# Differential attention with two PSUM banks that swap roles, and a new order of maxima, low parts and rotations

## The diff under test

The two banks 6 and 7 swap roles from tile to tile by a table made ahead. The first group of transposes is issued ahead of the next tile's scores and the second right behind them, the first unit then runs seven of its eight steps in one piece, and where there is one unit the values use the bank of the transposes. VectorE takes both maxima of the next tile ahead of the low part of the second group, and makes the low part of the third group after the next tile's combination. The rotation of q and of k is cut into halves at different tiles, and the third silu comes ahead of the previous head's gating.

```diff
+def df_banks(h, y, x):
+    units, turned, out = [y, x, y, x], [], []
+    for t, of in enumerate(df_steps(0, h)[1:]):
+        two, pv = len(of) > 1, t % 2 or t == LT
+        units += [x, y][:len(of)]
+        turned.append(y)
+        out.append(x if two else y)
+        if not (two and pv):
+            x, y = y, x
+    return units, turned, out, x, y
...
 # TensorE, probs_t
                         if g == 0:
                             pe.wait_ge(S.df_p, n9 + t + 1)
-                        if t or g:
+                        else:
                             pe.wait_ge(S.df_ptc, g0 + 3 * t + g)
...
 # TensorE, start of a head
                     values_to_rows(n, v, 0, 1)
-                    if h:
-                        pe.wait_ge(S.df_ptc, g0)
                     unit(z, 0)
...
 # TensorE, a tile
                     for t, units in enumerate(steps[1:]):
-                        if t + 1 < TILES:
+                        if t:
+
+                            pe.wait_ge(*unit_evac(*steps[t][-1 if DF_TURN_BANK[h][t] == DF_TURN_BANK[h][t - 1] else 0]))
+                        probs_t(t, 0)
+                        if t < LT:
                             scores(t + 1)
-                        if t and len(steps[t]) > 1:
-                            pe.wait_ge(*unit_evac(*steps[t][1]))
-                        probs_t(t, 0)
-                        if t and (t - 1) % 2:
+                            probs_t(t, 1)
+                        if t and t % 2 == 0:
                             pe.wait_ge(S.df_o, o0 + t // 2)
                         if t < LT:
-                            unit(*units[0], 0, 3)
-                            probs_t(t, 1)
-                            unit(*units[0], 3, 7)
+                            unit(*units[0], 0, 7)
                             probs_t(t, 2)
                             unit(*units[0], 7, KT)
                         else:
                             unit(*units[0])
                         pe.wait_ge(S.df_ptc, g0 + (3 * (t + 1) if t < LT else 3 * LT + 1))
                         if len(units) > 1:
                             unit(*units[1])
                         if t % 2 or t == LT:
-                            pe.wait_ge(*unit_evac(*units[0]))
+                            if len(units) > 1:
+                                pe.wait_ge(*unit_evac(*units[0]))
                             values(t // 2)
...
 # ScalarE, a tile
                         highs(t, 0)
                         if t < LT:
+                            highs(t, 1)
                             exps(t + 1, 0)
-                            highs(t, 1)
                             exps(t + 1, 1)
                             highs(t, 2)
...
 # VectorE
-                def rotated(x):
+                def rotated(x, half):
 
                     dve.drain()
-                    v.stream_shuffle(xr[:, 0:TL], x[:, 0:TL], [(i + 16) % 32 for i in range(32)])
-                    dve.drain()
-                    v.tensor_tensor(xr[:, 0:TL], xr[:, 0:TL], sinT[:], ALU.mult)
-                    v.tensor_tensor(xc[:, 0:TL], x[:, 0:TL], cosT[:], ALU.mult)
-                    dve.drain()
-                    v.tensor_tensor(x[:, 0:TL], xc[:, 0:TL], xr[:, 0:TL], ALU.add).then_inc(S.rope_done, 1)
+                    if half == 0:
+                        v.stream_shuffle(xr[:, 0:TL], x[:, 0:TL], [(i + 16) % 32 for i in range(32)])
+                        dve.drain()
+                        v.tensor_tensor(xr[:, 0:TL], xr[:, 0:TL], sinT[:], ALU.mult)
+                    else:
+                        v.tensor_tensor(xc[:, 0:TL], x[:, 0:TL], cosT[:], ALU.mult)
+                        dve.drain()
+                        v.tensor_tensor(x[:, 0:TL], xc[:, 0:TL], xr[:, 0:TL], ALU.add).then_inc(S.rope_done, 1)
...
                     combined(0)
+                    silu_unit(z, 2)
                     if h:
                         gated_head(u - 1)
-                    silu_unit(z, 2)
-                    turns = {2: ("q", qraw), 6 if h == 0 else 4: ("k", kraw)} if h + 1 < HEADS else {}
+                    turns = {1: ("q", 0), 2: ("q", 1), 4: ("k", 0), 6: ("k", 1)} if h + 1 < HEADS else {}
                     for t in range(TILES):
                         if t < LT:
+                            lows(t, 0)
                             maxes(t + 1, 0)
-                            lows(t, 0)
                             maxes(t + 1, 1)
                             lows(t, 1)
-                            lows(t, 2)
                             scaled_e2(t + 1)
                             combined(t + 1)
+                            lows(t, 2)
                         else:
                             lows(t, 0)
```

More of the change, by code:

```diff
@@ L120, in df_steps, with df_tables @@
     return steps
+def df_banks(h, y, x):
[8 more added lines that the diff above has]
+    return units, turned, out, x, y
+def df_tables():
+    units, turned, out, x, y = {}, {}, {}, 7, 6
+    for h in range(HEADS):
+        units[h], turned[h], out[h], x, y = df_banks(h, y, x)
+    return units, turned, out
+DF_UNIT_BANK, DF_TURN_BANK, DF_OUT_BANK = df_tables()
 def unit_banks():
@@ L134, in unit_banks @@
                 else:
-                    order += [(z, n, (6, 7, 6)[n]) for n in range(NC)]
-                    for units in df_steps(l, p):
-                        order += [(c, n, 7 - i) for i, (c, n) in enumerate(units)]
+                    units = [(z, n) for n in range(NC)] + sum(df_steps(l, p), [])
+                    order += [(c, n, bank) for (c, n), bank in zip(units, DF_UNIT_BANK[p])]
             last = {}
@@ L840, in probs_t @@
                         for j, kt in enumerate(tiles):
-                            x = nc.tensor.transpose(ps[:, 6, j * P:(j + 1) * P], e1[:, t % 2, kt * P:(kt + 1) * P], ident[:])
+                            x = nc.tensor.transpose(ps[:, DF_TURN_BANK[h][t], j * P:(j + 1) * P], e1[:, t % 2, kt * P:(kt + 1) * P], ident[:])
                         x.then_inc(S.df_pt, 1)
@@ L849, in values @@
                             for a, b in ((vhi, aTh), (vlo, aTh), (vhi, aTl)):
-                                x = mm(ps[:, 7, 0:w], a[:, vtile, :], b[:, j, 0:w],
+                                x = mm(ps[:, DF_OUT_BANK[h][min(2 * pair + 1, LT)], 0:w], a[:, vtile, :], b[:, j, 0:w],
                                        start=(j == 0 and a is vhi and b is aTh),
@@ L1179, in highs @@
                         fn(aTh[:, 4 * g:4 * g + w, (t % 2) * P:(t % 2 + 1) * P],
-                           ps[:, 6, 0:w * P].rearrange("p (t n) -> p t n", n=P), ACT.Copy).then_inc(S.df_pth, 1)
+                           ps[:, DF_TURN_BANK[h][t], 0:w * P].rearrange("p (t n) -> p t n", n=P), ACT.Copy
+                           ).then_inc(S.df_pth, 1)
                     cached_high(n)
@@ L1462, in _ @@
                     dve.wait_ge(*unit_evac((r, l, "df", 0), NC - 1))
-                    rotated(x)
+                    rotated(x, 0)
+                    rotated(x, 1)
                 for h in range(HEADS):
@@ L1495, in lows @@
                         at = (slice(None), slice(4 * g, 4 * g + w), slice((t % 2) * P, (t % 2 + 1) * P))
-                        v.tensor_tensor(aTl[at], ps[:, 6, 0:w * P].rearrange("p (t n) -> p t n", n=P),
+                        v.tensor_tensor(aTl[at], ps[:, DF_TURN_BANK[h][t], 0:w * P].rearrange("p (t n) -> p t n", n=P),
                                         aTh[at].bitcast(F32), ALU.subtract).then_inc(S.df_ptc, 1)
@@ L1503, in out_pair @@
                             dve.wait_ge(S.o_store, 16 * n)
-                        v.tensor_copy(obuf[:, 2 * P * pair:2 * P * pair + w], ps[:, 7, 0:w]).then_inc(S.df_o, 1)
+                        v.tensor_copy(obuf[:, 2 * P * pair:2 * P * pair + w], ps[:, DF_OUT_BANK[h][min(2 * pair + 1, LT)], 0:w]
+                                      ).then_inc(S.df_o, 1)
                     value_low(n, 0, 1)
@@ L1534, in _ @@
                         if t in turns:
-                            r, x = turns[t]
+                            r, half = turns[t]
                             dve.wait_ge(*unit_evac((r, l, "df", h + 1), NC - 1))
-                            rotated(x)
+                            rotated(qraw if r == "q" else kraw, half)
                 normed_head((l + 1) * HEADS - 1)
```

## The program it belongs to

```python
def diff_attention(q, k, v, lam, subln_g, lam_init):      # 4 heads, two 64-dim maps, 128-dim values
    def block(qb):                                         # 128 queries
        s = jnp.einsum('bhqmd,bhkmd->bhmqk', qb, k).astype(F32) * scale
        p = jax.nn.softmax(s, axis=-1)
        a = (p[:, :, 0] - lam * p[:, :, 1]).astype(v.dtype)
        return jnp.einsum('bhqk,bhkd->bhqd', a, v)
    o = map_query_blocks(block, q)
    return rmsnorm(o, subln_g) * (1.0 - lam_init)
...
    qd = apply_axial_rope(diff_qk_heads(d_q), tables)
    kd = apply_axial_rope(diff_qk_heads(d_k), tables)
    k_all = jnp.concatenate([kd, k_ctx], axis=2)           # 1024 latent keys and 128 of context
    o_d = from_heads(diff_attention(qd, k_all, v_all, lam, diff_subln_g[l], lam_init))
    y = merge_branches(g, (o_na, o_f, o_d), (na_z, f_z, d_z), w_branch[l], w_out[l])
```

## The kernel as it stood

| | |
|---|---|
| median of 3 runs | 3277.64 us (3276.34 to 3281.8) |
| profiled execution | 3277.75 us, span 3276.0 us |
| TensorE busy | 3014.3 us (92% of the span) |
| VectorE, ScalarE, GpSimd busy | 1234.4, 1059.6, 751.4 us |
| granted TensorE clock, mean | 0.969 |
| chain that ended last | TensorE 78%, VectorE 8% |
| stretch 910 to 1035 us (in the changed stage of the first layer) | TensorE busy 116.15 of 125 us, VectorE 70.89, ScalarE 54.76, clock 1.00 |

### Its profile

The page is one execution under the profiler, slowest core; times in us unless marked ns, Lnnn a source line. Parts: engine busy times, 40 slices in busy tenths (PEclk is TensorE's granted clock), DMA queues, the critical chain, the costliest instruction groups (busy, mean ns, idle before and its releaser), DMA issues.

```text
span 3276.0 us, 43366 instructions
## 1 busy us (share of the span) xinstructions
PE 3014.3 (92%) x18348; PEld 2834.6 (87%) x18348; DVE 1234.4 (38%) x2030; ACT 1059.6 (32%) x1865; POOL 751.4 (23%) x332
## 2 busy tenths in 40 slices
PE   7899999899999999799979999988999999996996
PEld 2899999799888889799978999987998888886996
DVE  2434432114545654121233434321155556433222
ACT  2333332213444444211133333322133444432112
POOL 2322221122112121024423222202121121201540
PEclk9899999999999999799989999999999999998998
DMA  6311223012111111454222221220211111115432
GB/s 236 133 50 56 64 63 98 17 57 64 35 43 44 42 47 57 145 191 154 92 92 91 73 70 40 63 83 13 89 37 36 43 57 29 55 42 178 148 98 90
DMA packets 251281, 255.06 MB, mean 78 GB/s; under 512 B 8400, under 2 KB 217808, under 8 KB 249808
## 3 DMA queue, kind: packets, MB, share of 16 engines
q1 hardware_dynamic: 251088, 252.29, 23.8%
HBM read 193.54 MB, written 58.72 MB: 77 GB/s over the span
## 4 chain that ended last, share of the span: by engine, by line
PE 78%; DVE 8%; DMA 5%; ACT 4%; POOL 2%; issue 2%; DVEq 1%; SPq 1%; POOLq 0%; ACTq 0%
PE ps L601 38%; PE ps L584 19%; PE ps L639 5%; PE ps L850 3%; PE ps L737 3%; PE ps L841 2%; PE ps L790 2%; DMA wraw<-w_branch 2%; PE ps L725 2%; POOL wlo L1605 2%; DMA oraw<-outs_dram 1%; PE ps L666 1%; PE ps L625 1%; PE ps L656 1%; DVE e L1489 1%
## 5 line engine op out<-in xcount | busy, mean ns | idle before, releaser
L601 PE MATMUL ps<-hhi,whi 128*128 128x384 f32 x2592 | 910.5, 351 | 34.9 <-POOL wlo L1605 15.4
L1605 POOL TENSOR_TENSOR wlo<-wraw,whi 128x1024 fp32r<-128x1024 f32 (+1 forms) x200 | 445.2, 2227 | 2043.8 <-ACT whi L932 2043.8
L601 PE MATMUL ps<-hhi,wlo 128*128 128x384 f32 x2592 | 874.6, 337 | 0.0
L601 PE MATMUL ps<-hlo,whi 128*128 128x384 f32 x2592 | 874.2, 337 | 0.0
L601 PEld LDWEIGHTS ps<-hhi,whi 128*128 128x128 f32 x2592 | 491.8, 190 | 64.1 <-DVE aTl L1496 25.1
L601 PEld LDWEIGHTS ps<-hlo,whi 128*128 128x128 f32 x2592 | 491.9, 190 | 0.8
L601 PEld LDWEIGHTS ps<-hhi,wlo 128*128 128x128 f32 x2592 | 490.6, 189 | 0.0
L932 ACT ACTIVATE whi<-wraw 128x1024 fp32r<-128x1024 f32 (+1 forms) x200 | 186.7, 934 | 275.1 <-PE ps L584 155.3
L1472 DVE TENSOR_REDUCE stat<-ps 128x1 f32<-128x1152 f32 x144 | 177.0, 1233 | 131.8 <-PE ps L639 131.8
L584 PE MATMUL ps<-hhi,whi 128*128 128x384 f32 x768 | 176.9, 338 | 16.5 <-SPq L349 5.2
L584 PE MATMUL ps<-omh,whi 128*128 128x384 f32 x576 | 140.2, 353 | 55.0 <-POOL wlo L1605 54.7
(11 more groups left out here) (172 smaller groups left out, 4621.6 us busy)
## 6 DMA issues: line engine op xcount, KB each, us to landing
wraw<-w_in SPq DMA_DIRECT2D x128, 512.0 KB, 4.9
gates_dram<-gst SPq DMA_DIRECT2D x48, 576.0 KB, 3.3
gth<-gates_dram SPq DMA_DIRECT2D x48, 576.0 KB, 5.2
oraw<-outs_dram SPq DMA_DIRECT2D x24, 576.0 KB, 4.9
wmod<-w_mod SPq DMA_DIRECT2D x6, 2048.0 KB, 20.2
wraw<-w_mod SPq DMA_DIRECT2D x24, 512.0 KB, 4.0
wraw<-w_branch SPq DMA_DIRECT2D x48, 256.0 KB, 3.6
bias<-rpb SPq DMA_DIRECT2D x8, 1280.0 KB, 7.5
```

The source lines that it names most:

```text
L601: x = mm(ps[:, bank, 0:CH], a[:, s % 2, k, :], b[:, k, n * CH:(n + 1) * CH], start=(k == 0 and a is whi and b is hhi), stop=(k == KT - 1 a ...
L1605: g_.tensor_tensor(wlo[:, s % 2, 0:kt, :], wraw[:, n % 2, 0:kt, :], whi[:, s % 2, 0:kt, :].bitcast(F32), ALU.subtract).then_inc(S.w_lo, 1)
```

## A guess before measuring

The prediction took TensorE, almost without gaps in the differential-attention stage, to set the time as work plus waits. About 112 us of added waits less some 55 us back gave about 60 us slower: 3338 us, range 3305 to 3375.

## Measured

The edit cost 2.2% of the run time.

| | before | after |
|---|---|---|
| median time, us | 3279.52 (3276.34 to 3281.8, 4 runs) | 3350.85 (3349.09 to 3357.2, 4 runs) |
| ratio to before, 95% interval | | 1.0222 (1.0204 to 1.0239): slower |
| span of the profiled execution, us | 3276.0 | 3347.3 |

What follows compares the result with a forecast made beforehand.

Steps and rivals of the forecast that it cites:

- The length of the new chain: Differential attention, scores' end to late low part: 7.0 us against 5.0 us of TensorE work, about 112 us waiting in 56 tiles.
- The strongest way to the other side: Back-to-back maxima start exponentials earlier; TensorE waits only 0.5 us, cost about 28 us, time about 3250 us; faster: chance 0.09.
- What the change gives back: TensorE waits removed in differential attention over two layers: some 55 us, small waits included.
- the waits of the transposes for low parts: Ahead of the transposes, 17.6 us in one layer, mostly behind a whole rotation; split halves leave perhaps a third.
- The silu's wait: TensorE's wait for the third silu behind the previous head's gating, 7.3 us per layer, is removed.
- the evacuation's: With the values in the other bank, the wait for the gate's evacuation, about 7 us per layer, goes.
- The 0.2 us at the second units: TensorE's wait after the third transpose group, about 0.2 us at most tiles, also goes.
- TensorE's busy time: In the differential-attention stage the change leaves TensorE's work alone and only moves its waits.

## Review

### Why the prediction was right, and where a term was off

The prediction of 3338 us (3305 to 3375) forecast a slower kernel; 3350.85 us was measured against 3279.52 before. The main cause is the one it named: the low part of the third transpose group now stands behind the next tile's combined probabilities, and TensorE has to wait for it before the second unit, or before the values. With that one line put back the changed kernel took 3243.0 us, 107.8 less; with that one line moved in the kernel before, nothing else changed, it took 3373.0 instead of 3276.2 us.

**The length of the new chain.** The prediction counted 7.0 us from the end of the scores to the late low part and 5.0 us of work for TensorE, so 2 us of waiting in 56 tiles, 112 us. The changed kernel's chain is 6.9 us. The waits are 94.6 us at 52 second units and 16.9 us at 12 products with the values, 111.5 us in all: almost all of it in the 56 tiles counted, about 2.0 us each, and 0.17 us in each of the other eight. The kernel before had 8.6 us here, so the term's net is 103 us of waiting. What the chain consists of is shown by taking pieces out and putting one in: without the combination (1.42 us) ahead of the low part, these waits were 26.4 us and the time 3249.1 us; with 0.60 us of another low part put between the two maxima, they were 147.9 us and the time 3416.2 us.

**The strongest way to the other side** was that maxima in a row start the exponentials so early that only 0.5 us of waiting is left. The maxima do shorten the chain: separating them again made the kernel 65.3 us slower. But the sum already held them back to back, and the second exponential, the scaling and the combination remain.

**What the change gives back** was mis-sized. The prediction counted some 55 us, though the terms it named add up to more: two thirds of 35 us at the transposes, 15 us for the silu and 14 us for the evacuation are 52 us, and 0.2 us at 56 tiles would make it 63. The failing step is this term of the sum: the waits of the transposes for low parts, of which a whole rotation's share was to fall to a third. The table has TensorE's waits over the whole execution, in us ("low part 3" is that of the third transpose group).

| TensorE waits, us | before | after | after, low part 3 early |
|---|---|---|---|
| second units, for a low part | 8.6 | 94.6 | 8.8 |
| values, for a low part | none listed | 16.9 | 2.0 |
| transposes, for a low part | 22.9 | 22.2 | 33.7 |
| scores, for the third silu | 12.7 | none | none |
| values, for the gate's or v's evacuation | 16.2 | none | none |
| sum | 60.4 | 133.7 | 44.5 |
| time | 3279.5 and 3276.2 | 3350.9 | 3243.0 |

The silu's wait (12.7 us) and the evacuation's (16.2 us) went as forecast. The transposes' did not: 22.9 to 22.2 us. So 29.6 us came back, not 55, and 103 less 29.6 is 73 us, beside 71.3 measured. The prediction's 17.6 us a layer at the transposes was also not all to be had: it is a row of weight loads, and the matmuls themselves waited 11.5 us a layer. The 0.2 us at the second units stayed as well (8.6 and, with the low part early, 8.8 us). In time, the change without its late low part gave back 33.2 us.

In the first layer the rotation did shrink: six waits of 1.64 to 3.19 us before; after, the first half of a rotation costs 1.55 or 1.56 us three times. But new waits filled the place. The second group's transposes now stand right behind the next tile's scores and need the first low part at once. Where that low part is late, because ScalarE copies a weight block ahead of the first group's high part or a rotation half is still running on VectorE, TensorE waits. One of each from the timeline of the changed kernel, with the idle time in brackets:

```profile
971.05 1.05 ACT L954 ACTIVATE whi<-wraw 128x1024 fp32r<-128x1024 f32 x1
...
972.00 0.59 ACT L1201 ACTIVATE aTh<-ps 128x512 fp32r<-128x512 f32 x1
...
972.62 0.69 DVE L1522 TENSOR_TENSOR aTl<-ps,aTh 128x512 fp32r<-128x512 f32 x1 [8.07 <-ACT aTh L1201]
...
973.37 0.65 PE L864 MATMUL ps<-ident,e 128*128 128x128 f32 x4 [0.44 <-DVE aTl L1522]
...
991.59 0.66 PE L864 MATMUL ps<-ident,e 128*128 128x128 f32 x4 [1.55 <-DVE aTl L1522]
```

In the first pair of steps the weight copy (1.05 us) delays high part and low part, and TensorE loses 0.44 us; the last line is a rotation half's. The split was not run alone, so how much of it pays is open.

**What the waits do not account for.** That the waits alone come so near to the 71.3 us is chance: beside them two parts of TensorE's busy time, which the prediction held unchanged, almost cancel. The waits are read from profiled executions, so their spans are compared here. Putting the low part back took 89.2 us off the listed waits and 102.5 us off the span (3347.3 to 3244.8), and TensorE's busy time fell by 15.6 us, from 3017.5 to 3001.9, at the same number of instructions. In the kernel before, the late low part alone added 79.4 us of listed waits, 97.5 us of span and 17.3 us of busy time. This part is the clock: in its chain the changed kernel has ten whole units of 6.00 to 6.04 us, each right after a wait for the late low part, where the others take up to 4.5 us. Ten times some 1.55 us is 15.5 us, an estimate that comes to the 15.6. In three of the ten the granted clock was read right behind the wait: 0.56, 0.62 and 0.53. With the late low part alone there are nine, and in the kernel before, or with the low part put back, none. The granted clock in the stage's two layers was 0.99 and 0.98 with the late low part in the changed kernel, 1.00 in both without it.

The other way round, the changed kernel with the low part early has 15.9 us of waits less than the kernel before, but 31.2 us of span and 12.4 us of TensorE's busy time less. The granted clock in the stage was 0.99 in both layers of the kernel before, against 1.00; how the 12.4 us divide between the clock and fewer changes between units and transposes was not separated.

### What to carry to other kernels

When a small operation is moved behind a long one on an engine that is itself mostly idle, ask who waits for the small one, and compare what the waiting engine still has to do with the length of the chain in front of it: here 5 us against 7, in 56 tiles. VectorE was busy 38% of the span before and 37% after, and its order alone moved the time by 108 us. A bundle of changes that loses can still hold a gain: with the one line put back the rest is 1.0% faster than the kernel before.

### What the runs showed of the hardware that was not expected

Waits of about 2 us, repeated tile after tile, also cost clock. The first line is a unit of the changed kernel after a 2.00 us wait, the second the stretch right behind it. The columns are the stretch, its length, busy time and instructions of TensorE's matmuls and weight loads, VectorE, ScalarE and GpSimd, granted clock, DMA share and GB/s:

```profile
964.60:968.20 3.60, 3.59 (x12) 3.60 (x13) 0.00 (x0) 0.00 (x0) 0.00 (x0) 0.56 0.02 5
968.20:970.50 2.30, 2.30 (x14) 2.27 (x14) 0.00 (x0) 0.00 (x0) 0.00 (x0) 0.95 0.00 0
```

Until the wait began at 962.60 us TensorE was busy and the granted clock was 1.00. After the wait TensorE ran almost wholly at the lower of its two levels (1.2 of 2.4 GHz), then nearly at the upper. The unit took 6.04 us, where another one of the same size, at 877.77 us, took 4.46: 1.6 us on top of the wait. Not every wait has this: the unit at 877.77 us also came after a wait of 2.02 us. In the changed kernel's chain ten whole units were slow in this way. With 0.60 us more in the chain, and so waits of 2.4 us on average before the second units, 25 took more than 5.7 us; with waits of at most 0.5 us there (low part before the combination) none did. The Trainium skill, on the page "TensorE: Matmul & The Clock Gate", section "HAM oscillation — how this bites in real kernels", describes a kernel whose matmuls start at the lower level again after each wait for data; this trace agrees in kind, with waits for VectorE in place of DMA and a granted clock of 0.56.
